# VectorE's order of level products, copies and differences in the gate tiles of a two-block network

### What does this kernel compute?

```python
GLA_HEADS, GLA_DK, GLA_DV, GLA_CHUNK = 4, 96, 192, 16

def gla_mixer(q, k, v, log_a, g_out, out_norm):
    qc = chunked(q) * GLA_DK ** -0.5
    kc, vc = chunked(k), chunked(v)
    b = lax.cumsum(chunked(log_a), axis=3)
    causal = jnp.tril(jnp.ones((C, C), dtype=bool))
    diff = b[..., :, None, :] - b[..., None, :, :]
    decay = jnp.exp(jnp.where(causal[:, :, None], diff, -jnp.inf))
    attn = jnp.einsum('bhnid,bhnjd,bhnijd->bhnij', qc, kc, decay)
    o_intra = jnp.einsum('bhnij,bhnjv->bhniv', attn, vc)
    ...  # plus the state carried from chunk to chunk
    o = rmsnorm_2(o, out_norm) * jax.nn.silu(g_out)
```

### Which lines change?

In the last step of the value tiles VectorE now also does the seventh level: its products, the copy of the level before, and then the next differences. In the gate tiles a level's products and the copy of the level before follow one another in one step, after the eviction of tiles 1 and 3, and the next differences come one step later (after tile 2). The last copy follows tile 5. ScalarE takes the eighth exponential one step earlier. TensorE's order is unchanged, and so is the work of every engine.

```diff
             dense_act(act, "gla_g", nothing,
-                      extra={(0, 1): lambda: level_exp_act(act, 7), (0, 3): lambda: level_exp_act(act, 8),
+                      extra={(0, 0): lambda: level_exp_act(act, 7), (0, 3): lambda: level_exp_act(act, 8),
                              (0, 5): lambda: gg_act(act, 0)})
...
+            def seventh_level():
+
+                level_mul_dve(dve, 6)
+                take_dve(dve, 6)
+                level_sub_dve(dve, 7)
             dense_dve(dve, "gla_v", nothing,
-                      extra={(0, 2 * j): lambda j=j: (level(2 * j), level(2 * j + 1)) for j in range(3)})
+                      extra={(0, 0): lambda: (level(0), level(1)), (0, 2): lambda: (level(2), level(3)),
+                             (0, 4): lambda: (level(4), level(5)), (0, 5): seventh_level})
             dense_dve(dve, "gla_g", evac_scaled(lambda i, t: (gg[:, t, :], 96, S, 1.0), rstd2),
-                      extra={(0, 0): lambda: (level_mul_dve(dve, 6), level_sub_dve(dve, 7)),
-                             (0, 1): lambda: take_dve(dve, 6),
-                             (0, 2): lambda: (level_mul_dve(dve, 7), level_sub_dve(dve, 8)),
-                             (0, 3): lambda: take_dve(dve, 7), (0, 4): lambda: level_mul_dve(dve, 8),
-                             (0, 5): lambda: take_dve(dve, 8), (0, 6): lambda: take_dve(dve, 9)})
+                      extra={(0, 1): lambda: (level_mul_dve(dve, 7), take_dve(dve, 7)), (0, 2): lambda: level_sub_dve(dve, 8),
+                             (0, 3): lambda: (level_mul_dve(dve, 8), take_dve(dve, 8)), (0, 5): lambda: take_dve(dve, 9)})
```

### What does the profiler show before the change?

How to read it: one execution, slowest core, us unless ns; L and a number is a source line. 1 busy time by engine, 2 the same in 40 slices (tenths; PEclk the granted TensorE clock), 3 DMA queues, 4 the chain that set the end, 5 groups by cost and what they waited for, 6 DMA issues and landing times.

```text
span 2565.3 us, 32379 instructions
## 1 busy us (share of the span) xinstructions
PE 2467.2 (96%) x12362; PEld 1992.7 (78%) x12362; DVE 1334.8 (52%) x2050; ACT 964.9 (38%) x1469; POOL 152.0 (6%) x130
## 2 busy tenths in 40 slices
PE   7999998999999999999999999999999888999998
PEld 6888886679878888876867788878887557888887
DVE  4334336665454344345854666643534873666633
ACT  4222227532343223244324433432323763433323
POOL 2000001013020000030000100000110000000000
PEclk9999999999999999999999999999999999999999
DMA  4333232220123332231112233322844102233321
GB/s 136 98 93 96 99 91 66 73 67 1 58 83 98 93 95 93 96 87 49 39 56 68 75 97 98 90 98 91 164 120 128 44 15 66 83 98 98 98 92 73
DMA packets 310738, 215.81 MB, mean 84 GB/s; under 512 B 40905, under 2 KB 294364, under 8 KB 310632
## 3 DMA queue, kind: packets, MB, share of 16 engines
q1 hardware_dynamic: 307368, 200.40, 27.2%
q0 software_dynamic: 3264, 13.94, 1.6%
HBM read 212.17 MB, written 8.44 MB: 86 GB/s over the span
## 4 chain that ended last, share of the span: by engine, by line
PE 85%; DVE 7%; ACT 5%; issue 2%; DMA 0%; POOL 0%; POOLq 0%; DVEq 0%; ACTq 0%
PE bank L513 16%; PE bank L515 16%; PE bank L514 16%; PE bank L699 6%; PE bank L697 6%; PE bank L698 6%; PE bank L872 2%; ACT arena L2642 1%; DVE arena L2566 1%; PE bank L2068 1%; DVE wL L418 1%; PE bank L2475 1%; ACT wH L382 1%; PE bank L1560 1%; PE bank L1574 1%
## 5 line engine op out<-in xcount | busy, mean ns | idle before, releaser
L513 PE MATMUL bank<-xH,wH 128*128 128x512 f32 (+2 forms) x1992 | 796.1, 400 | 22.3 <-DVE xL L771 10.8
L514 PE MATMUL bank<-xL,wH 128*128 128x512 f32 (+2 forms) x1992 | 782.3, 393 | 0.0
L515 PE MATMUL bank<-xH,wL 128*128 128x512 f32 (+2 forms) x1992 | 782.1, 393 | 0.0
L418 DVE TENSOR_TENSOR wL<-raw,wH 128x1024 fp32r<-128x1024 f32 (+2 forms) x365 | 453.1, 1242 | 546.0 <-ACT wH L382 545.4
L382 ACT ACTIVATE wH<-raw 128x1024 fp32r<-128x1024 f32 (+2 forms) x365 | 379.1, 1039 | 811.0 <-PE bank L515 388.6
L513 PEld LDWEIGHTS bank<-xH,wH 128*128 128x128 f32 (+2 forms) x1992 | 371.8, 187 | 125.5 <-issue 27.8
L514 PEld LDWEIGHTS bank<-xL,wH 128*128 128x128 f32 (+2 forms) x1992 | 372.1, 187 | 86.5 <-issue 5.3
L515 PEld LDWEIGHTS bank<-xH,wL 128*128 128x128 f32 (+2 forms) x1992 | 372.1, 187 | 86.5 <-issue 1.2
L697 PE MATMUL bank<-g_hi,wH 128*128 128x512 f32 x704 | 277.8, 395 | 1.2 <-DVE wL L418 1.2
L699 PE MATMUL bank<-g_hi,wL 128*128 128x512 f32 x704 | 278.8, 396 | 0.0
L698 PE MATMUL bank<-g_lo,wH 128*128 128x512 f32 x704 | 277.9, 395 | 0.0
(11 more groups left out here) (336 smaller groups left out, 2705.7 us busy)
## 6 DMA issues: line engine op xcount, KB each, us to landing
raw<-in_ffn_w_in SPq DMA_DIRECT2D x88, 512.0 KB, 3.8
raw<-in_w_up SPq DMA_DIRECT2D x88, 512.0 KB, 3.8
raw<-in_ffn_w_out SPq DMA_DIRECT2D x44, 512.0 KB, 3.4
raw<-in_w_down SPq DMA_DIRECT2D x44, 512.0 KB, 3.5
raw<-in_w_mix_in SPq DMA_DIRECT2D x28, 512.0 KB, 3.9
raw<-in_gla_w_in SPq DMA_DIRECT2D x16, 384.0 KB, 3.2
raw<-in_w_kv_shared SPq DMA_DIRECT2D x12, 512.0 KB, 7.9
rel_wide<-rel_rows POOLq DMA_DIRECT2D x12, 512.0 KB, 11.6
```

The lines of the kernel that those rows point to most:

```text
L418: nc.vector.tensor_tensor(wL[:, h, 0:n], raw[:, k, 0:n], wH[:, h, 0:n].bitcast(F32), ALU.subtract)\
L513: pe.matmul(o, wh, xa, start=a, stop=False)
L514: pe.matmul(o, wh, xb, start=False, stop=False)
L515: last = pe.matmul(o, wl, xa, start=False, stop=z)
```

### How fast was the old version?

| | |
|---|---|
| median of three runs | 2567.63 us (2567.5 to 2568.41) |
| profiled execution, its own time | 2567.06 us |
| profiled execution, span | 2565.3 us |
| TensorE matmul busy | 2467.2 us (96%) |
| VectorE busy | 1334.8 us (52%) |
| ScalarE busy | 964.9 us (38%) |
| chain that ended last | PE 85%, DVE 7%, ACT 5%, issue 2% |
| mean granted clock | 0.982 |

### What was predicted before the run?

The prediction took TensorE, nearly always busy in the gate stage, to set the end. Removed stops and slow stretch, less new stops of 2.8 and 0.6 us, were put at about 3.7 us: 2567.6 - 3.7 = 2563.9 us, range 2561.3 to 2567.2.

### What happened to the run time?

The kernel needs nearly the same time, 0.21% less.

| | before | after |
|---|---|---|
| median of 14 runs each | 2567.42 us (2564.42 to 2569.8) | 2561.74 us (2559.47 to 2568.13) |
| ratio, 95% interval | | 0.9979 (0.9972 to 0.9987) |
| profiled execution, its own time | 2567.06 us | 2561.88 us |
| profiled execution, span | 2565.3 us | 2560.1 us |
| gate stage: first product of the sixth level to the first output product (L2106) | 67.83 us | 65.21 us |

The kernel became 5.7 us faster in the median, about 5.4 us by the ratio (3.3 to 7.2). Of the 5.2 us between the two profiled spans, the gate stage accounts for 67.83 - 65.21 = 2.6 us; 0.6 us lie ahead of it, where the two kernels do the same, and 2.0 us behind it. Two slow executions, one of 4106.7 us of the kernel with the later two steps alone and one of 5162.96 us of the kernel before, are left out of every figure here.

The account below looks back on a forecast made before the run.

Parts of the forecast that it names:

- The three stops that wait for a masked copy vanish: Gate stage: TensorE's stops of 2.07, 2.08 and 1.50 us before level products, 5.65 us together, should all go.
- A new stop of 2.8 us comes ahead of the second gate tile: Gate stage: VectorE's products, copy, differences and residual end near 1291.4 us, the first gate tile is issued by 1288.6 us.
- Two further new stops of about 0.6 us: Later two steps of the gate stage: VectorE's line outlasts TensorE's, leaving stops of about 0.6 us each.
- 3.8 + 4.9 + 0.9 us of VectorE against 3.6 + 5.6 us of TensorE: Later two gate steps: VectorE's line of work set against TensorE's, claimed to leave stops of about 0.6 us each.
- The slow stretch goes with the first stop; the stage saves 3.7 us: Gate stage: low clock behind the first stop goes, 1.6 us; products at 1331.50 us come about 3.7 us earlier.
- The prediction's way to a slower time: New gate-stage stops of 2.8, 0.6 and 0.6 us each bring a 1.6 us slow stretch: 2568.7 us; chance of slower 0.04.
- Behind the stage only TensorE's own tiles remain: Behind the products at 1331.50 us TensorE's tiles alone set the time, so the end moves by about 3.7 us.
- The rival that moving the seventh level forward brought the gain: Follow-up theory, gate stage: later two steps alone would save under 1 us there, time as before; no chance given.

### Why was the prediction right in its direction and short in its size?

The main cause of the 5.7 us: TensorE stops less in the gate stage, from the first product of the sixth level to the first output product, which became 2.6 us shorter (67.83 to 65.21 us); the work behind it then begins 2.6 us earlier and, in the median, loses about 3 us less to stretches in which TensorE's granted clock is at the lower of its two levels. With a stop of 2.6 us put back behind the changed stage, both parts were gone (2566.6 us against 2567.3 us for the kernel before).

1. *The three stops that wait for a masked copy vanish.* Right. They were 2.07, 2.08 and 1.50 us, 5.65 us together, and none is left: the level products follow their tile without a gap.

2. *A new stop of 2.8 us comes ahead of the second gate tile, since products, copy and differences now stand ahead of its weight residual.* Right: 2.64 us, released by the residual. With the differences alone moved behind the first eviction the stop fell to 0.37 us.

3. *Two further new stops of about 0.6 us.* Right in place, too large: 0.37 and 0.38 us. The terms that were named, 3.8 + 4.9 + 0.9 us of VectorE against 3.6 + 5.6 us of TensorE, come to 0.4 us and not to 0.6 us.

4. *The slow stretch goes with the first stop; the stage saves 3.7 us.* This step failed. Its own terms, 5.65 us of old stops and 1.6 us of slow stretch less new stops of 2.8, 0.6 and 0.6 us, already come to 3.3 us; and the low clock did not go. Before, the level products behind the first stop took 5.44 us, not 3.81 us, at a granted clock of 0.69 on the mean of that stretch, so 1.63 us more. After, the low clock stands behind the new stop of 2.64 us: the dense tile took 6.97 us, from 1290.89 to 1297.86 us, against 5.62 us at full clock in the kernel with the differences moved, so 1.35 us more. The stage therefore saved 5.65 us of old stops less 3.39 us of new ones, plus 0.28 us of the low clock: 2.5 us by this sum, 2.6 us measured. The prediction's way to a slower time, a slow stretch behind each of the three new stops, came true for the first stop alone. Where that stop was cut to 0.37 us, the granted clock stayed at 1.00 and the stage saved 6.3 us (67.85 - 61.58). The Trainium skill, page "TensorE: Matmul & The Clock Gate", Part 1, says that TensorE's clock is gated to one of two levels by how busy the array has lately been. The traces agree as far as they go: in all seven profiles that keep a first stop of 2.07 to 2.64 us the low clock follows it, in the one without it does not. Yet a stop of 2.08 us later in the stage of the kernel before was followed by none (3.81 us for the level products), so a stop's length alone does not decide.

5. *Behind the stage only TensorE's own tiles remain, so the end moves by what the stage saves.* This step failed as well, and by more. The stage saved 2.6 us, the median 5.7 us. What lies between is the clock of later work, and the mean granted clock of each execution shows it, sorted after the fact. At 0.985 the median is 2564.43 us for the kernel before (9 executions) and 2561.74 us for the changed one (18): 2.7 us apart, as the stage is. At 0.984 they are 2.8 us apart (2565.81 us of 9 and 2563.04 us of 5). But of the changed kernel 18 of 25 executions stood at 0.985, of the kernel before 11 of the 58 whose clock is on record at that or more, and none of 11 with the stop put back.

   One place can be seen in the profiles, a projection with 36 output columns near 1905 us, behind a stop of 1.97 us in every one. The five profiles that begin it by 1902.90 us ran its 24 matmuls in 5.6 to 5.7 us, at full clock. The one that begins it at 1904.27 us, with the stop put back, took 6.8 us, and the two that begin it at 1906.21 and 1907.02 us, both of the kernel before, took 8.4 us, most of it at 0.50. One of the five is also the kernel before, in an execution that had reached the gate stage 4 us sooner (1275.55 us, not 1279.43 us). So here the time at which the work begins tells the clock, and the kernel does not. The same page says, in the same part and of a kernel's start, that the time at the low clock varies from run to run with the moment at which the work begins. The traces show the like far behind the start: two executions of the unchanged kernel lay 6 us apart (2567.06 and 2561.17 us) with stages of 67.83 and 67.87 us.

That the measured time still lay within 2.2 us of the forecast is luck: the stage saved 1.1 us less than was forecast, and the work behind it, which was to save nothing of its own, some 3 us. The whole change of 0.21% (0.13 to 0.28%) leaves open on which side of 0.2% it lies, and the forecast had put most of its chance within 0.2%.

Open stays how these 3 us divide, as eight profiles are too few to place them. From the first output product to the end they show 1.4 us: 1216.3 us on the mean in the five in which that product starts by 1344.1 us, and 1217.7 us in the three in which it starts at 1345.3 us or later. Nor is earlier always better: the six profiles that begin the attention earlier took longer for it (226.2 to 227.3 us, against 224.1 us in two profiles of the kernel before), and with the differences moved the work behind the stage began earliest of all and took 1217.2 us. The stop that was put back is also a stop itself, and was not told apart from the mere delay; its own profile shows full clock behind it.

The rival that moving the seventh level forward brought the gain fell: with that level left in its old place and only the later two steps changed, the stage saved 2.9 us and the kernel took 2562.37 us.

### What carries over to other kernels?

When work on a helper engine is moved ahead of what the main engine waits for next, add up the whole run of instructions ahead of that next release: here 2.3 us of differences that nobody needed yet cost 2.3 us of stop and 1.4 us of low clock behind it, and ate up what the first of three removed stops had given. Move only what the waiting engine needs, and leave the rest behind the release.

A gain of 0.1% in one stage is read from that stage in the trace, between the same two instructions, where it repeats to 0.1 us; the median of the whole kernel moved by twice as much here, because what later work loses to the clock changed with the time at which it begins. Where the mean granted clock of each execution is known, comparing executions at the same clock takes most of that out: 2.7 us here, against 2.6 us in the stage.

### What did the runs show of the hardware that was not expected?

A stop of 2.6 us put back behind the stage cost 4.9 us in the median, and the 2.6 us of stops taken away in it had given 5.7 us: delays on TensorE's line did not simply add up.

Single executions of one unchanged kernel took 2561.17 to 2572.29 us, while the stage under study was 67.83 to 67.87 us long in its three profiles. In them one and the same projection took 5.6 us when it began at 1902.26 us and 8.4 us when it began at 1906.21 or 1907.02 us, behind the same stop of 1.97 us.
